# A weight ring of eight slots in place of six in a fused decoder block

### Which function is being tuned?

```python
# x: (8, 4096, 1024) float32, one layer
h = rms_norm(x, pre_norm_g)
rnn_x, rnn_gate, q, k, v, attn_gate, merge_logits = split(h @ w_in)      # 1024 -> 6656
c = causal_depthwise_conv(rnn_x, conv_w, conv_b)                         # width 4
y_rnn = rg_lru(c, w_rg_a, b_rg_a, w_rg_x, b_rg_x, lru_lambda)            # gated linear recurrence
br_rnn = (y_rnn * silu(rnn_gate)) @ w_rnn_out
y_attn = sliding_window_sink_attention(q, k, v, attn_sinks)              # window 128, 16 heads, ALiBi
br_attn = (y_attn * silu(attn_gate)) @ w_attn_out
g_rnn, g_attn = split(sigmoid(merge_logits + b_gate))
out = (g_rnn * br_rnn + g_attn * br_attn) @ w_out
x = x + rms_norm(out, post_norm_g)
```

### Which lines change?

The ring gets two more slots of 128 x 2048 bf16 and two more semaphores. Sizes of other buffers, the order tables and the work are as they were; all that depends on NRING is the number of slots and how far SyncE issues loads ahead.

```diff
-NRING = 6
+NRING = 8
...
- ws0 ws1 ws2 ws3 ws4 ws5 xt0 xt1 xres0 xres1 xres2 xres3 st0 st1 st2 st3
+ ws0 ws1 ws2 ws3 ws4 ws5 ws6 ws7 xt0 xt1 xres0 xres1 xres2 xres3 st0 st1 st2 st3
```

### What did one profiled run look like?

How to read it: one execution, slowest core, us unless ns; L and a number is a source line. 1 busy time by engine, 2 the same in 40 slices (tenths; PEclk the granted TensorE clock), 3 DMA queues, 4 the chain that set the end, 5 groups by cost and what they waited for, 6 DMA issues and landing times.

```text
span 1389.2 us, 33264 instructions; the slowest of 8 cores (1376.4 to 1389.2 us)
## 1 busy us (share of the span) xinstructions
PE 1248.7 (90%) x8568; PEld 702.0 (51%) x8704; DVE 1073.9 (77%) x2608; ACT 856.4 (62%) x2084; POOL 459.2 (33%) x615
## 2 busy tenths in 40 slices
PE   0467787999999999999999999999999999999996
PEld 0134444445654475545664475545664465545644
DVE  1058687888878897888888897889888897889723
ACT  2147577557766676667766676667766676756611
POOL 2103242444223442334224432334224251333322
PEclk9779799999999999999999999999999999999998
DMA  9959799897244735554444735554444736353473
GB/s 155 165 122 148 164 189 175 187 189 230 98 152 149 242 126 180 183 193 148 149 145 153 249 122 184 183 182 150 158 140 155 252 114 223 118 210 129 138 247 131
DMA packets 64117, 233.55 MB, mean 168 GB/s; under 512 B 7232, under 2 KB 7360, under 8 KB 63936
## 3 DMA queue, kind: packets, MB, share of 16 engines
q1 hardware_dynamic: 58176, 210.97, 46.2%
q0 software_dynamic: 5760, 20.45, 11.6%
HBM read 235.07 MB, written 36.70 MB: 196 GB/s over the span
## 4 chain that ended last, share of the span: by engine, by line
PE 70%; DMA 11%; DVE 7%; issue 6%; ACT 4%; POOL 2%; SPq 0%; DVEq 0%; ACTq 0%; POOLq 0%
PE bk L381 45%; PE bk L504 7%; PE bk L390 6%; DMA wring<-scr 5%; DVE cacc L714 3%; PE sbk L442 3%; PE bk L415 2%; DMA scr<-wP 2%; PE bk L452 2%; DMA xt<-x 2%; PE bk L468 2%; DMA dmask_sb<-dmask 1%; PE bk L428 1%; POOL cacc L888 1%; PE bk L516 1%
## 5 line engine op out<-in xcount | busy, mean ns | idle before, releaser
L381 PE MATMUL bk<-hT,wring 128*128 128x512 bf16 x2587 | 604.9, 384 | 41.1 <-DMA wring<-scr 15.6
L381 PEld LDWEIGHTS bk<-hT,wring 128*128 128x128 bf16 x2688 | 256.5, 99 | 330.7 <-issue 58.4
L650 ACT ACTIVATE probs<-SC,nm 128x129 bf16<-128x129 f32 x512 | 199.4, 399 | 54.2 <-DVE nm L781 42.5
L714 DVE SCALAR_TENSOR_TENSOR cacc<-xr,pv,cacc 128x512 f32<-128x512 f32 x192 | 182.3, 950 | 29.7 <-POOL cacc L888 13.9
L781 DVE CUSTOM_DVE_ANT_0 SC<-sbk,dmask_sb,dc 128x128 f32<-128x128 f32 x512 | 149.0, 346 | 0.6 <-DVE sbk L777 0.2
L888 POOL TENSOR_SCALAR cacc<-xr,pv 128x512 f32<-128x512 f32 x64 | 64.9, 1014 | 251.9 <-DVE Wt L729 199.2
L666 ACT ACTIVATE Mt<-bk,dc 128x512 f32<-128x512 f32 x128 | 83.7, 686 | 91.4 <-PE bk L381 64.4
L915 POOL TENSOR_TENSOR mrg<-Mt 128x512 bf16<-128x512 f32 x64 | 93.3, 1461 | 124.4 <-DVE Mt L822 124.3
L390 PE MATMUL bk<-wring,hT 128*128 128x256 bf16 x1024 | 125.6, 277 | 9.4 <-DMA wring<-scr 9.2
L900 POOL TENSOR_TENSOR Wt<-Wt,e 128x512 f32<-128x512 f32 x64 | 90.8, 1432 | 117.3 <-ACT e L606 82.2
L381 PE MATMUL bk<-ygr,wring 128*128 128x512 bf16 x506 | 120.0, 379 | 7.3 <-DVE yo L808 4.6
(11 more groups left out here) (88 smaller groups left out, 1744.6 us busy)
## 6 DMA issues: line engine op xcount, KB each, us to landing
wring<-scr SPq DMA_DIRECT2D x304, 512.0 KB, 5.9
scr<-wP POOLq DMA_DIRECT2D x38, 512.0 KB, 14.2
xt<-x SPq DMA_DIRECT2D x32, 512.0 KB, 7.5
xres<-x SPq DMA_DIRECT2D x32, 512.0 KB, 5.9
out<-xres SPq DMA_DIRECT2D x32, 512.0 KB, 7.6
gpre<-gbc SPq DMA_DIRECT2D x1, 512.0 KB, 6.7
gpost<-gbc SPq DMA_DIRECT2D x1, 512.0 KB, 6.7
wga<-wG POOLq DMA_DIRECT2D x1, 256.0 KB, 33.4
```

Of the source, the lines that this page charges most:

```text
L381: ins = e.matmul(bank(key)[:], lhsT=ws[:, d, j * 128:(j + 1) * 128], rhs=rhs[:, d, :], start=(d == 0), stop=(d == 7))
L650: e.activation(out=P(H)[:, k, 0:129], in_=SC[s][:, k, :], func=AF.Exp, scale=-1.0, bias=nm[s][:, k:k + 1], accum_out=den[U % 2][:, c:c + 1 ...
L714: ins = e.scalar_tensor_tensor(out=cacc[n % 2][:], in0=xr[n % 2][:, k:k + TC], scalar=pv[:, PV_CW + i * 4 + k:PV_CW + i * 4 + k + 1], in1= ...
```

### How long did it take before?

| | |
|---|---|
| time, median of 3 runs | 1394.12 us (1393.0 the lowest) |
| profiled execution, time / span of the slowest core | 1390.94 us / 1389.2 us |
| TensorE (PE) busy | 1248.7 us, 90% |
| VectorE, ScalarE, GpSimd busy | 77%, 62%, 33% |
| PE busy in 0 to 35, 35 to 70, 70 to 105, 105 to 140 us | 3.03, 15.41, 22.05, 27.59 us |
| PE busy in 300 to 610, 610 to 920, 920 to 1230 us | 299.98, 302.01, 301.07 us |
| DMA share of the same seven stretches | 0.93, 1.00, 0.54, 0.95 / 0.52, 0.49, 0.51 |
| PE idle until a load of the ring landed, whole span | 26.4 us, 11 times |
| a load of the ring, issue to landing, min / median / max | 3.2 / 5.9 / 21.7 us |

### What was predicted before the run?

Past 300 us it took TensorE, about 97% busy, as the bound, so only the start could change: +6 us for the mask, -12 us of ring waits, sum -6, 1388 us, 8 times in 10 between 1377 and 1400.

### What happened to the run time?

Change in run time: +0.47%.

With eight slots the kernel takes 1400.27 us (median of 5 runs, 1399.47 the lowest) against 1394.12 us: 1.0047 of the time before, 95% interval 1.0027 to 1.0067. It is slower by a little over 6 us, where 6 us less had been forecast. In one of the five runs (1532.78 us) one die ran at a lower clock: the medians hold such runs and the ratios leave them out, so that a ratio and a difference of two medians can be about 1 us apart.

The account below looks back on a forecast made before the run.

Parts of the forecast that it names:

- The mask's delay: At the start, the mask's load stands behind eight casts instead of six, goes out near 67 us, lands about 6 us late.
- The other transfers of that queue: SyncE's transfers besides the mask: no term of their own; the rest of the start moves with the mask's 6 us.
- What the deeper lead regains: Before 340 us, TensorE waits 24.5 us for ring loads; two thirds of 18 us, 12 us, should go.
- Nothing past 300 us: Past 300 us TensorE is busy about 97% of each stretch; a deeper ring can't help there.
- The forecast's way to lose: At the start, the mask lands a full 13 us late, casts come late too, only 6 us of ring waits go: 1401 us.

### Why was the prediction wrong?

**The main cause.** SyncE issues its loads in one queue and stops at every wait. With the deeper ring the first step's loads run two pieces further, so whatever stands behind them in the queue waits for two more casts of the weights (GpSimd's DMAs that convert them to bf16). Two transfers pay for that: the attention mask, which goes out 13 us later, and one tile of x, which goes out 34 us later. With these two put back, and the ring and its loads as deep as in the change, the kernel took 1392.33 us, 0.9973 of the time before (0.9957 to 0.9988) where the change has 1.0047: their places cost some 10 us. The mask's late place alone, put into the kernel with six slots, costs some 8 us (1402.62 us against 1394.99, ratio 1.0060 with an interval of 1.0035 to 1.0085), as much as the whole change within the intervals. What the deeper ring saves elsewhere pays for a part.

**The mask's delay: right.** The forecast let the mask go out near 67 us and land 3 to 8 us late, say 6. It went out at 66.94 us and landed at 79.3 instead of 72.2, 7 us late; TensorE's same work stood 8.2 us later right after it, as the mean of the cores. It was also right that this does not come back by itself: with the mask late in the six-slot kernel TensorE was 10.0 us later than before at 60 us and 11.8 at 1200.

**The other transfers of that queue: the step that failed first.** The forecast's sum had only the mask behind the casts; of the rest of the start it said only that it moves with the mask. But every transfer in that queue stands behind the next pieces' casts. The second tile of x of the second chunk left at 80.23 us before and at 114.55 after, behind a cast that GpSimd had issued only at 104.90. ScalarE, which works in a fixed order, waited 11.36 us for it, and TensorE 9.0 us for a result of VectorE that had to wait for ScalarE. The mean of the cores lost some 6 us there. Moving that tile of x back, with the mask already back, took the ratio from 1.0015 to 0.9973, 0.42% or 6 us. The sum had this term at nothing, and it could be read beforehand: the table of the order shows what stands behind the step that waits for the eleventh cast, and the trace when that cast is issued (97.5 us in the kernel before).

**What the deeper lead regains: right in kind, two to three times too large.** The forecast counted 12 us. Up to 290 us TensorE did regain that: the same weight load started 14.5 us later than before at 110 us and 2.3 us later at 290 us (mean of the cores), and TensorE's waits for weight loads in 130 to 285 us fell from 15.8 to 0.5 us on the slowest cores. Then 9 us went again in one place: a load of the ring that was issued at 285.19 us took 33.82 us to land, where the same load had taken 17.00, and TensorE waited 10.5 us for it instead of 2.9. In these two traces the net is 12 - 9 = 3 us. The runs say 4 to 5: 0.9973 with the mask and the tile of x put back, 0.9963 with eight slots and SyncE's queue in the order of six.

Put together from the runs, the sum is +6 for the mask as forecast (4.5 and 8 us in the two runs that moved it alone), +6 for the tile of x, and -4 to -5 for the ring: +7 to +8 us, where 6 to 7 was measured. Each measured term has an interval of 2 us or more to either side. The tile of x alone would have brought the forecast from -6 to 0, the smaller gain alone to +1 or +2; the measured time needs both.

In 210 to 290 us the DMA engines were 0.85 busy before and 0.99 after, and 0.99 or 1.00 on the slowest core of each kernel with eight slots. While the slow load was on its way (285 to 319 us, share of the 16 engines), the casts' queue (q0) and the loads' queue (q1) were served side by side:

```profile
q0 software_dynamic: 659, 2.42, 52.5%
q1 hardware_dynamic: 1091, 3.97, 46.0%
```

The Trainium skill, "DMA: Bandwidth & Descriptors", section "Queues, rings and completion order", says that each DMA engine goes round between the queues that have work. The trace agrees, since neither queue held back the other, 52.5% to 46.0%, and from 299 to 325 us the transfers of the two queues land by turns, one of each every 6 to 7 us. The kernel before shares the engines in much the same way (46.9% for the casts and 51.3% for the loads in the same 34 us). What differs is the number of transfers ahead of the slow load: when it was issued, seven earlier ones of its queue had not landed (six loads and a tile of x), in the kernel before three (two loads and a tile of x). Over all cores of all six traces this load took 12 to 14 us to land with two ahead of it, 17 to 18 with three, 24 to 32 with six and 29 to 36 with seven. So here the loads that left earlier only waited longer in flight. That the casts beside them make the long landing is read from these traces: no run took the casts away. It is shown that the wait comes with the eight slots (11.6 us with mask and x back) and not with late casts alone (no step with six slots and a late mask, at a DMA share of 0.88).

**Nothing past 300 us: right.** From 300 to 1200 us TensorE's delay against the kernel before changes by at most 0.7 us in every kernel tried, so deeper or not, the ring does not bound the steady part.

**The forecast's way to lose: near in time, half by luck.** It named a mask 13 us late and casts that come late with it, at 1401 us. The time is nearly that, but by another sum: a mask some 7 us late, a tile of x for 6 that it did not name, and a ring that regains 12 us and gives most of it back.

The two slots are worth something once the order is freed of them: with eight slots and SyncE's queue in the order of six, so that only the wait for a free slot looks further back, the kernel took 1390.79 us, 0.9963 of the time before (0.9947 to 0.9979).

### What carries over to other kernels?

A ring's depth that also sets how far ahead an in-order queue issues is two changes in one: besides the slots, it moves every other transfer of that queue behind waits that come later. Before deepening it, list what shares the queue, and look in the trace when the last thing that each of them will now stand behind is done; keep the order and deepen the slots alone, if that is possible. And look at the DMA share where the lead is to help: waits that vanish ahead of a full stretch can come back in it.

### What did the runs show of the hardware?

The cores of one execution, with the same program, do not lose alike. In the changed kernel the eleventh cast took 9.10 us to land on core 5 and 5.31 us on core 6; there TensorE waited 9.0 and 1.8 us behind the same tile of x, and the cores ended at 1397.9 and 1382.7 us. In that trace all the odd cores had the longer wait, 9.0 to 11.2 us, and of the even ones none had more than 5. It is not the odd cores as such: in all six traces that cast is slower on one core of each pair of neighbours (0 and 1, 2 and 3, and so on; 6.4 to 9.2 us) than on the other (4.9 to 7.3 us), and which of the two it is changes from trace to trace. With the mask late in the six-slot kernel it took 9.01 us on core 4 and 5.21 on core 5. The time is the slowest core's, so a wait that is long on some cores counts in full. Why the cast is slower on one of a pair was not tried.
